# Projection stage: squares of x in a block's last slots, wider transposes, the normed tile ahead of the convolution taps

## The diff under test

The squares of x stood in slots 0 to 3 of a block and were those of the next block's x; now, in slots 17, 18, 22 and 23, they are those of the block after next, with the inverse root behind the last (block 1's stand in slots 3, 5, 6 and 8 of block 0). The load of x stands behind the fourth stored tile (`m == 3`) and no longer behind the sixth. The transposes go from slots 10, 12, 14, 16 to 10, 13, 17, 19. On a `gc` slot VectorE writes the due normed tiles between the product `u` and the taps, not behind the taps. The amount of work is the same.

```diff
@@ -35,7 +35,8 @@
 
 NORMS = [("ks", 0, 2), ("kw", 1, 6), ("conv", 0, 7), ("q", 0, 7), ("q", 1, 11), ("conv", 1, 12), ("q", 2, 12), ("q", 3, 16), ("conv", 2, 17), ("conv", 3, 23)]
 NNM = len(NORMS)
-T_SLOTS = {10: 0, 12: 1, 14: 2, 16: 3}
+T_SLOTS = {10: 0, 13: 1, 17: 2, 19: 3}
+SQ_SLOTS = {17: 0, 18: 1, 22: 2, 23: 3}
 NRING = 5
 
 ADA_BLOCK = [1, 1, 2, 3, 4, 4, 5, 6]
@@ -327,7 +328,7 @@
                                 else:
                                     dst = k_s[i][:, cols]
                                 E.dma_start(out=dst, in_=nst[M % 4][:]).then_inc(s_spill[M % 4], 16)
-                                if m == 5 and tb + 2 < NTB:
+                                if m == 3 and tb + 2 < NTB:
                                     for s in range(4):
                                         E.wait_ge(s_xn, 4 * (tb + 1) + s + 1)
                                         E.dma_start(out=xs[s], in_=x_t[4 * (tb + 2) + s]).then_inc(s_xs[s], 16)
@@ -516,10 +517,14 @@
                                     if ci >= 2:
                                         E.wait_ge(s_u, ci - 1)
                                     E.copy(out=xin[ci % 2][:], in_=mainb(pos)).then_inc(s_xin, 1)
-                                if tb + 1 < NTB and j < 4:
-                                    square_x(tb + 1, j)
-                                if tb + 1 < NTB and j == 4:
-                                    rstd_x(tb + 1)
+                                if tb == 0 and j in (3, 5, 6, 8):
+                                    square_x(1, (3, 5, 6, 8).index(j))
+                                if tb == 0 and j == 8:
+                                    rstd_x(1)
+                                if tb + 2 < NTB and j in SQ_SLOTS:
+                                    square_x(tb + 2, SQ_SLOTS[j])
+                                if tb + 2 < NTB and j == 23:
+                                    rstd_x(tb + 2)
                             for M, kind, i, tbm in norms_at(pos):
                                 if M >= 2:
                                     E.wait_ge(s_G, M - 1)
@@ -597,6 +602,18 @@
                             mod_h(0, i)
                         E.wait_ge(s_rv, 16)
 
+                        def norm_out(pos):
+                            for M, kind, i, tbm in norms_at(pos - 2):
+                                E.wait_ge(s_rs, M + 1)
+                                if M >= 4:
+                                    E.wait_ge(s_spill[M % 4], 16 * (M // 4))
+                                if kind == "conv":
+                                    src, gain = cv[i % 2][:], pv[:, PV_COG + i:PV_COG + i + 1]
+                                else:
+                                    src = mainb(tbm * NSL + SLOTS.index((kind, i)))
+                                    gain = qg8[:] if kind == "q" else pv[:, PV_KSG + i:PV_KSG + i + 1]
+                                E.scalar_tensor_tensor(out=nst[M % 4][:], in0=src, scalar=gain, in1=rs[M % 2][:], op0=ALU.mult, op1=ALU.mult).then_inc(s_nrm, 1)
+
                         def ada_step(i, kc):
                             if kc == 0:
                                 E.wait_ge(s_wa[1], 16 * (i // 2 + 3))
@@ -628,6 +645,7 @@
                                     E.wait_ge(s_xin, ci + 1)
                                     E.wait_ge(s_halo, tb + 1)
                                     E.tensor_tensor(out=u[:, i, 2:TB + 2], in0=mainb(pos), in1=xin[ci % 2][:], op=ALU.mult).then_inc(s_u, 1)
+                                    norm_out(pos)
                                     E.wait_ge(s_u, ci + 1)
                                     if ci >= 2:
                                         tbp, ip = (ci - 2) // 4, (ci - 2) % 4
@@ -649,16 +667,8 @@
                                     E.wait_ge(s_mm, pos + 1)
                                     E.tensor_copy(out=V[:, n, :, :, 0:64], in_=mainb(pos)[:, 0:256].rearrange("p (b g d) -> p b g d", b=2, g=2))
                                     E.tensor_tensor(out=gates[:, n, :], in0=mainb(pos)[:, 256:280], in1=rv[:], op=ALU.add).then_inc(s_vd, 1)
-                            for M, kind, i, tbm in norms_at(pos - 2):
-                                E.wait_ge(s_rs, M + 1)
-                                if M >= 4:
-                                    E.wait_ge(s_spill[M % 4], 16 * (M // 4))
-                                if kind == "conv":
-                                    src, gain = cv[i % 2][:], pv[:, PV_COG + i:PV_COG + i + 1]
-                                else:
-                                    src = mainb(tbm * NSL + SLOTS.index((kind, i)))
-                                    gain = qg8[:] if kind == "q" else pv[:, PV_KSG + i:PV_KSG + i + 1]
-                                E.scalar_tensor_tensor(out=nst[M % 4][:], in0=src, scalar=gain, in1=rs[M % 2][:], op0=ALU.mult, op1=ALU.mult).then_inc(s_nrm, 1)
+                            if not (tb < NTB and kind == "gc"):
+                                norm_out(pos)
                         for kv in range(2):
                             for hf in range(2):
                                 E.wait_ge(s_hid, kv * 2 + hf + 1)
```

## What the kernel has to compute

```python
h = rms_norm(x, norm1_g[l]) * (1.0 + sc1) + sh1
proj = h @ w_in[l]                       # 1024 -> q, k, v, gates, gate_b, gate_c, xin
q, kc_raw, vc_raw, ks, vs, kw, vw, g_logit, gate_b, gate_c, xin = jnp.split(proj, split_at, axis=-1)
q = rms_norm(q.reshape(...), q_norm_g[l])          # ks and kw in the same way
conv = gate_b * causal_dwconv(gate_c * xin, conv_mix_w[l])      # 3 taps
mixed = concatenate([group_rms_norm(attn, ...), group_rms_norm(conv, ...)])
x = x + g1 * (mixed @ w_out[l])
...                                      # then a SwiGLU with a depthwise convolution
```

## Baseline

| | |
|---|---|
| time, 3 runs | 2562.05 us median (2553.83 to 2566.2) |
| the profiled execution: its time | 2575.26 us |
| its span, slowest core (all 8: 2517.3 to 2572.6) | 2572.6 us |
| first and last product of the projection start | 69.1 us; about 505 us |
| PE busy in the stretch 240 to 290 us, granted clock | 43.9 of 50 us, 1.00 |
| PE busy, granted clock, 180 to 190 us | 1.08 of 10 us, 0.70 |
| PE busy, granted clock, 350 to 360 us; 360 to 370 us | 0.93 of 10 us, 0.56; 9.59 of 10 us, 0.76 |
| one product of eight matmuls at full clock | 1.89 us |
| GpSimd, one tile of normed x (L696) | 2.94 us mean, x32 |
| VectorE, three taps L636, L638, L640, mean | 687, 1037, 795 ns |

### One profiled run, no edit

One profiled execution on the slowest core, in us unless ns is written; L12 is line 12 of the kernel. 1 busy time (PEld: TensorE's weight loads), 2 busy tenths in 40 slices (PEclk: granted clock), 3 DMA queues, 4 the chain that ended last, 5 costly groups with the idle time before them and its releaser, 6 DMA issues. The chain is left out here.

```text
span 2572.6 us, 55068 instructions; the slowest of 8 cores (2517.3 to 2572.6 us)
## 1 busy us (share of the span) xinstructions
PE 2183.4 (85%) x18611; PEld 1405.1 (55%) x18611; DVE 1206.9 (47%) x2833; ACT 1257.0 (49%) x1942; POOL 718.2 (28%) x617
## 2 busy tenths in 40 slices
PE   6878878867867988888888656999999999999998
PEld 1434434445545555555555434666666666666665
DVE  0455656457635444424331123555555555555554
ACT  1444535436657788888888712232323333232322
POOL 4256353034533323222221221111111111111111
PEclk8999989968989999999999977999999999999999
DMA  9823425346868321202010163000000000000000
GB/s 243 177 92 93 134 90 130 71 96 105 124 124 128 78 82 36 64 26 74 18 59 18 58 234 118 34 34 34 34 34 34 34 34 34 34 34 34 34 18 34
DMA packets 65116, 190.71 MB, mean 74 GB/s; under 512 B 10856, under 2 KB 36912, under 8 KB 61952
## 3 DMA queue, kind: packets, MB, share of 16 engines
q1 hardware_dynamic: 56688, 157.34, 19.2%
q0 software_dynamic: 8160, 29.86, 9.0%
HBM read 172.99 MB, written 61.64 MB: 91 GB/s over the span
## 5 line engine op out<-in xcount | busy, mean ns | idle before, releaser
L947 ACT ACTIVATE m_PT<-m_slot 128x1024 bf16<-128x1024 f32 (+2 forms) x768 | 722.4, 976 | 210.9 <-PE m_sum L887 68.5
L1245 ACT ACTIVATE f_A<-f_ring,pv 128x256 f32<-128x256 f32 x352 | 166.8, 474 | 714.6 <-PE f_ring L1209 714.6
L1213 PE MATMUL f_ring<-f_hT,f_wf 128*128 128x256 bf16 x2816 | 369.1, 273 | 50.5 <-DVE f_act L1286 43.8
L1209 PE MATMUL f_ring<-f_hT,f_wf 128*128 128x258 bf16 x2816 | 373.8, 274 | 21.9 <-DVE f_act L1286 17.2
L1277 DVE SCALAR_TENSOR_TENSOR f_t<-f_ring,pv,f_A 128x256 f32<-128x256 f32 x352 | 170.1, 483 | 469.4 <-ACT f_A L1245 469.4
L856 PE MATMUL m_slot<-m_qS,m_ksT 128*128 128x512 bf16 (+3 forms) x1152 | 334.9, 366 | 56.6 <-ACT m_PT L947 43.1
L1194 PE MATMUL f_down<-f_wf,f_act 128*128 128x512 bf16 x1408 | 357.0, 380 | 0.0
L887 PEld LDWEIGHTS m_sum<-w_V,m_PT 128*128 128x128 bf16 x5424 | 261.0, 99 | 155.7 <-issue 42.6
L1209 PEld LDWEIGHTS f_ring<-f_hT,f_wf 128*128 128x128 bf16 x2816 | 271.9, 98 | 132.7 <-issue 41.0
L1213 PEld LDWEIGHTS f_ring<-f_hT,f_wf 128*128 128x128 bf16 x2816 | 270.0, 98 | 104.7 <-issue 67.3
L887 PE MATMUL m_sum<-w_V,m_PT 128*128 128x65 bf16 x5424 | 292.8, 196 | 34.7 <-DVE m_tmp L993 20.0
(11 more groups left out here) (181 smaller groups left out, 2739.0 us busy)
## 6 DMA issues: line engine op xcount, KB each, us to landing
p_wr<-w_ada SPq DMA_DIRECT2D x8, 2304.0 KB, 12.3
w_ffn_scratch<-w_ffn POOLq DMA_DIRECT2D x22, 768.0 KB, 13.2
f_wf<-w_ffn_scratch SPq DMA_DIRECT2D x22, 768.0 KB, 25.4
w_early<-x SPq DMA_DIRECT2D x32, 512.0 KB, 11.6
m_xr<-x SPq DMA_DIRECT2D x32, 512.0 KB, 10.3
out<-m_xr SPq DMA_DIRECT2D x32, 512.0 KB, 2.8
f_x1t<-out SPq DMA_DIRECT2D x16, 1024.0 KB, 5.0
out<-f_x1t SPq DMA_DIRECT2D x16, 1024.0 KB, 4.0
```

Of the source, the lines that this page charges most:

```text
L947: E.activation(out=PT[p % 3][:, 0:n], in_=slot[p % len(SLOTB)][:, 0:n], func=AF.Exp).then_inc(s_exp, 1)
L1209: m = E.matmul(out=b[:, 0:TBF + 2], lhsT=wg(c, kc), rhs=hT[:, kc, :], start=(kc == 0), stop=(kc == 7))
L1213: m = E.matmul(out=b[:, 0:TBF], lhsT=wu(c, kc), rhs=hT[:, kc, 2:TBF + 2], start=(kc == 0), stop=(kc == 7))
L1245: E.activation(out=A0[k % 3][:], in_=ring[place["G", fb, c] % 4][:, 0:TBF], func=AF.Identity, scale=fw(0, c)).then_inc(s_A, 1)
```

## Expected

The prediction took the projection to be bound by TensorE, with holes: busy for 43.9 of a quiet block's 50 us. From 2562.05 us, 37.5 us for the x load and about 8 for TensorE's waits, 45 together, gave 2517 us, range 2500 to 2535.

## On the chip

Change in run time: -1.1%.

The changed kernel took 2534.93 us (median) against 2562.05 us: the ratio is 0.9887 with a 95% interval of 0.9854 to 0.9920, so it is faster by 1.1%, some 29 us by the ratio and 27 by the medians. Some executions (two of five after, one of five before) run in a slower state at a lower clock: they count in these medians, not in the ratio, and without them the medians are 2534.43 and 2560.26 us, 26 us apart.

A forecast was written before the change was run, and what follows sets the result against it.

The forecast's parts named there:

- The queue waits ahead of the x load, in program order, for GpSimd's sum: Projection, at 339 us: x leaves only after GpSimd's sum of the conditioning weights; ScalarE then stands 10.22 us at its square.
- So I count the whole 37.5: Projection: two pairs of blocks take 17.1 and 20.4 us over 100; issuing x earlier wins back all 37.5 us.
- A quarter of the 34 us: Projection: TensorE waits 17.9 us for hT and 15.9 for normed tiles; wider distances and earlier tiles save about 8 us.
- other readers of the banks: Projection: once hT and normed tiles come sooner, the other readers become the last ones, so only a quarter is counted.
- the sum said 45: Projection: the x load's 37.5 us and about 8 us from TensorE's waits, 45 us in all, with no work added.
- The four squares at a block's head also go: Projection, head of a block: the four squares of x no longer stand there; no size of its own was given.
- All of it moves the end, because the later stages start from the projection's last tiles: Behind the projection: the whole 45 us gained there reaches the kernel's end.
- The way to slower: Projection: x lands after slot 17 in six blocks, ScalarE stands 61 us against 38 gained, 2585 us; slower at 0.02.

## Looking back

### Why the prediction was right in its direction and range, and which terms were off

The forecast was 2517 us, in a range of 2500 to 2535, from 37.5 us for the x load and 8 us for two VectorE waits, all of it reaching the end. The time came to 2534.93 us, at the range's upper edge. The main cause of the measured outcome is that the load of x no longer stands in the SyncE queue behind the wait for GpSimd's weight sum. Moved alone, it ends the projection 23.3 us earlier and brings 11 us in the time (ratio 0.9958), and with the load put back the changed kernel takes 2560.67 us (ratio 0.9988) and nothing is left. The second cause is the normed tile ahead of the taps. It brings 16.7 us more in the projection and 17 in the time (ratio 0.9893 with the load), which is the whole change's time already.

- The queue waits ahead of the x load, in program order, for GpSimd's sum: right. In the kernel before, the sum ended at 338.25 us and x left at 339.21. In the changed kernel x leaves at 294.38 us and the weight load only at 307.68, and no square waits for x. The Trainium skill's page "DMA: Bandwidth & Descriptors", in the section on the anatomy of one DMA, says that a semaphore wait is served by the issuing sequencer ahead of the dispatch; the traces agree, since nothing of the queue leaves between 305.74 and 323.40 us in the kernel with the load alone.
- "So I count the whole 37.5", the excess of four blocks over 50 us each: this term was too large for the load by itself. With the load alone the projection ended 23.3 us earlier. The forecast took the length of the one quiet block as the floor of all four. Two of them stayed at 52.8 and 54.1 us, so their excess was not the x load's. The two stalled ones stopped at 53.2 and 53.9, and in these the stores of normed tiles stood in the same queue behind the same wait, and VectorE stood 5.39 us for a buffer. But that is not what keeps them long: in the changed kernel this wait is gone, as the squares a block ahead let GpSimd end its sum some 12 us earlier in the block, and the two are still 3.9 and 3.4 us longer than the quiet one (50.2 and 49.7 against 46.3). All four are the blocks in which GpSimd makes a sum; what that costs them is open.
- "A quarter of the 34 us" that TensorE waited for hT and for normed tiles, "about 8 us": too small. The normed tile ahead of the taps brought 16.7 us and the wider transposes 6.2, together 22.9. The forecast had other readers of the banks become the last ones. They did only in part: TensorE's 15.9 us behind the normed tile and 17.9 behind hT are both off the list, with 13.2 us behind squares as the largest that stays. The two errors of size cancel by luck: 23.3, 16.7 and 6.2 us less 1.5 for the moved squares are the 44.7 us that the projection gained, where the sum said 45.
- "The four squares at a block's head also go": right for blocks 1 to 7, where their new place is worth 7.9 us. But the same edit moved block 1's squares from slots 0 to 3 to slots 3 to 8 of block 0, so TensorE stood 10.16 us for the first normed x, and the first interval of blocks went from 49.7 to 56.2 us. With the squares left where they were the projection ended at 459.2 us, with them moved at 460.7. The forecast did not look at block 0.
- "All of it moves the end, because the later stages start from the projection's last tiles": this step failed, and it is why the time stands at the edge. They do start from there, yet attention has no fixed length. On average over all executions that the ratio counts the mean core's end came 22.3 us earlier and the slowest core's 25.4, where the projection had gained 41 to 45. Attention's part from the first to the third block's store took 170 to 217 us for the same work: the DMA engines carry the casting copies of the feed-forward weights there, and the slowest core stood 26.5 us for its loads. With the copies issued later this part took 168 to 170 us on every core, the change was worth 36.2 us and not 27, and the mean core gained 34.3. So the copies are the cause of more than half of the loss; some 7 us of it stay without one.
- The way to slower, x landing behind slot 17 in each block: no square waited for x with the load at the fourth tile, so it did not come. It is real with the load behind the sixth tile, where ScalarE stood 37.9 us in five blocks.

What stays open: whether neighbouring cores that leave the projection together disturb each other more. Pairs at most 2.0 us apart took 200.2 us a core from attention's first to its third store, pairs over 9 us apart 183.8. The Trainium skill's page "Trainium Architecture — The Big Picture", in the section on the hierarchy, says that two cores share one HBM stack, 0 with 1 and so on; the pattern agrees with it, but no run held all else fixed and moved only the distance.

### What to carry to other kernels

A queue that takes its transfers in program order holds back everything behind a wait. So ask of each wait in it who stands behind: here it was first the input load (23.3 us in the projection) and, once that was ahead, the stores whose buffers VectorE needed, which cost little. A wait that shows on an engine is not yet one that costs time. Where an engine's output frees another's bank, write it ahead of the engine's own long chain (16.7 us for moving no work at all). And before a gain is carried to the end, look at whether the later stages have the same length on all cores in the profile before. Here the same work took 173 to 203 us, and half of the gain was lost there and around it. A single profile of each kernel would have hidden this: it showed 35.6 us on the mean core, all executions together 22.3.

### What the runs showed of the hardware that was not expected

From attention's first to its third block's store every core runs the same instructions. This took 170 to 217 us with 22 casting copies of 768 KB about it, and 168 to 170 us on all 16 cores of the two profiles without. From 683 to 696 us the slowest core's TensorE stood 13.14 us for one load of 512 KB, and from 690 to 700 us its granted clock was 0.50, that is 1.2 GHz. TensorE resumed at 696.66 us, so about 3 us of its work ran at the slower clock; from 700 us on the clock was back at 0.97:

```profile
690.00:700.00 10.00, 3.12 (x15) 1.59 (x17) 0.00 (x0) 0.77 (x1) 0.00 (x0) 0.50 0.78 213
700.00:720.00 20.00, 19.47 (x205) 11.79 (x207) 8.71 (x23) 15.17 (x17) 7.25 (x9) 0.97 0.29 70
```
